# Rotary products of six tiles in one row, and the order of lowering, rounding and taps around a loop over heads

### What does this kernel compute?

```python
proj = h @ p['w_in']
q_a, c_raw, pe_raw, glu_a, glu_b = jnp.split(proj, cuts, axis=-1)
q = (rms_norm(q_a, p['g_q_a']) @ p['w_q_b']).reshape(B, S, N_HEADS, QK_NOPE + QK_ROPE)
c_new = rms_norm(c_raw, p['g_kv_a'])        # 256 latent channels
pe_new = rope(pe_raw, pos)                  # 32 channels, the rotary key
...
s = (q_lat . c_keys + q_pe . pe_keys) * ATTN_SCALE      # 8 heads, 1024 keys
s = jnp.where(pos[:, None] >= k_pos[None, :], s, NEG_INF)
pr = jax.nn.softmax(s, axis=-1)
...
u = glu_a * jax.nn.sigmoid(glu_b)
cv, new_buf = causal_dwconv(u, conv_buf, p['w_dw'], p['b_dw'])   # 31 taps, 512 channels
cv = jax.nn.silu(layer_norm(cv, p['g_cln'], p['b_cln']))
out = jnp.concatenate([attn, cv], axis=-1) @ p['w_out']
...
m = rms_norm(mem, p['g_mem']); k = m @ p['w_xk']; v = m @ p['w_xv']   # memory tokens
```

### Which lines change?

1. The rotary products of far tiles 0 to 5 are no longer made one tile at a time behind the third to the eighth tile, but all six behind the latent products of the sixth. Tiles 6 and 7 stay behind the pass.
2. In the loop over heads, heads 2 and 6 lose their special order: `lower` now comes before `find_top` of the next head, and the exponential before the copy of the memory product and `top_diagonal`, as for the other heads.
3. The first exponential of the loop comes behind the eviction of head 1 instead of ahead of it.
4. The rounding of the fifth memory unit (`split_hi(4)`) moves from the end of head 1's turn to head 2's, between its eviction and its exponential.
5. Of the convolution's taps, the one in the far pass (`taps(12)`) is taken out there and all later ones move up by one; in the loop, head 1's turn has two taps instead of three, and head 3's has three instead of one: two of them directly behind `find_top` and one behind `second_tops`, and with that the sum of the convolution's halves too.

```diff
--- before.py
+++ after.py
@@ -440,8 +440,9 @@
                 if k == 1:
                     queries_in()
                     fill("key2", 5)
-                if k >= 2:
-                    rotary(k - 2)
+                if k == 5:
+                    for j in range(KD - 2):
+                        rotary(j)
                 if k == 5:
                     pe.wait_ge(sem("mem_summed"), 3)
                     total("mem_total", 6, [mem_sq[:, 0, :]], N_MEM)
@@ -1127,13 +1128,16 @@
             copy_key_rope(3)
             copy_values(7)
             copy_memory(0)
-            exponential(0)
             for hd in range(HEADS):
                 if hd + 1 < HEADS:
                     evict(hd + 1)
                 if hd == 0:
+                    exponential(0)
+                if hd == 0:
                     split_hi(2)
-                if hd > 0 and hd not in (2, HEADS - 2):
+                if hd == 2:
+                    split_hi(hd + 2)
+                if hd > 0:
                     exponential(hd)
                 if hd == 5:
                     wait_freed(act, "cv_total")
@@ -1144,9 +1148,7 @@
                 copy_memory(MEM_EARLY + hd)
                 if hd + 1 < HEADS and hd not in (1, 3):
                     top_diagonal(hd + 1)
-                if hd in (2, HEADS - 2):
-                    exponential(hd)
-                if hd + 3 < MEM_MIX:
+                if hd + 3 < MEM_MIX and hd != 1:
                     split_hi(hd + 3)
                 if hd == 6:
                     sqrt(cv_rstd[:, :], "cv_var", NEAR, D_CONV)
@@ -1424,7 +1426,6 @@
             dve.wait_ge(sem("inverted"), 3)
             for k in range(0, KD, 4):
                 mem_scale(k)
-            taps(12)
             reciprocal(key_rstd[:, :], key_rstd[:, :], "x_total", "inverted")
             for l in range(KC):
                 for i in range(2):
@@ -1466,7 +1467,7 @@
                 wait_filled(dve, f"past_s{b}")
             nc.vector.tensor_reduce(s_tops[:, 0:1], ps[:, 6:8, :], mybir.AxisListType.XY, ALU.max
                                     ).then_inc(sem("s_top_parts"), 1)
-            taps(13)
+            taps(12)
             dve.wait_ge(sem("new_mask_in"), 16)
             wait_filled(dve, "s_new")
             nc.vector.tensor_tensor(probs[LOWER, PER_ROW // 2 * P:], acc("s_new", 0, DEC_S, LOWER), new_mask[:, :], ALU.add
@@ -1541,52 +1542,50 @@
                 wait_freed(dve, f"past_s{b}")
             dve.wait_ge(sem("s_exped"), 1)
             nc.vector.tensor_reduce(s_den[:, :], probs[:, :], AX_X, ALU.add).then_inc(sem("s_den_made"), 1)
-            taps(14)
+            taps(13)
             second_tops(0)
             wait_filled(dve, "new_probs")
             nc.vector.tensor_copy(new_probs_t[:, :], acc("new_probs", 0, R, slice(0, DEC_S))).then_inc(free("new_probs"), 1)
-            taps(15)
+            taps(14)
             mem_low(0)
-            taps(16, 2)
+            taps(15, 2)
             mem_low(1)
-            taps(18)
+            taps(17)
             wait_filled(dve, "s_den")
             nc.vector.reciprocal(s_inv[:, :], acc("s_den", 0, 1)).then_inc(free("s_den"), 1)
-            taps(19)
+            taps(18)
             wait_filled(dve, "o_lat")
             nc.vector.tensor_copy(o_lat[:, :, :], acc("o_lat", 0, KC * R).rearrange("p (l r) -> p l r", l=KC)
                                   ).then_inc(free("o_lat"), 1)
-            taps(20, 2)
+            taps(19, 2)
             wait_filled(dve, "s_out")
             nc.vector.tensor_copy(mix[:, 0:HEADS // 2, QUERIES:MAIN], acc("s_out", 0, HEADS // 2 * DEC_S).rearrange(
                 "p (a t) -> p a t", t=DEC_S)).then_inc(free("s_out"), 1)
-            taps(22, 2)
+            taps(21, 2)
             lower(0)
-            taps(24)
+            taps(23)
             for hd in range(HEADS):
                 if hd + 1 < HEADS:
                     evict_own(hd + 1)
-                if hd > 0 and hd not in (2, HEADS - 2):
+                if hd > 0:
                     lower(hd)
                 if hd + 1 < HEADS:
                     find_top(hd + 1)
-                if hd in (2, HEADS - 2):
-                    lower(hd)
                 if hd == 1:
-                    taps(26)
+                    taps(25)
+                if hd == 3:
+                    taps(28, 2)
+                if hd + 1 < HEADS:
+                    second_tops(hd + 1)
+                if hd == 0:
+                    taps(24)
+                if hd in (1, 2):
+                    taps(25 + hd)
                 if hd == 3:
                     taps(30)
                     dve.wait_ge(sem("tapped"), KU * CONV_W)
                     wait_filled(dve, "o_past")
                     nc.vector.tensor_tensor(cv_sum[:, :, :], cv[:, 0:2, :], cv[:, 2:4, :], ALU.add).then_inc(sem("cv_summed"), 1)
-                if hd + 1 < HEADS:
-                    second_tops(hd + 1)
-                if hd == 0:
-                    taps(25)
-                if hd == 1:
-                    taps(27, 2)
-                if hd == 2:
-                    taps(29)
                 if hd % 2 == 1 and hd >= 3:
                     take_out(hd // 2 - 1)
                 if hd == 4:
```

### What does the profiler show before the change?

One profiled execution on the slowest core, in us unless ns is written; L12 is line 12 of the kernel. 1 busy time (PEld: TensorE's weight loads), 2 busy tenths in 40 slices (PEclk: granted clock), 3 DMA queues, 4 the chain that ended last, 5 costly groups with the idle time before them and its releaser, 6 DMA issues.

```text
span 389.2 us, 7594 instructions; the slowest of 8 cores (387.0 to 389.2 us)
## 1 busy us (share of the span) xinstructions
PE 375.4 (96%) x3005; PEld 339.0 (87%) x3005; DVE 225.4 (58%) x528; ACT 149.4 (38%) x309; POOL 88.8 (23%) x90
## 2 busy tenths in 40 slices
PE   6999999999999999999999999999999999999992
PEld 6999755568798779989989989999999999999991
DVE  1166999889898787853273467074775554500004
ACT  2036780479655566485722431522111101101120
POOL 1300688042026546761210000202000000000002
PEclk9999999999999999999999999999999999999997
DMA  7999996694014511224999831878999999968971
GB/s 187 316 304 318 312 326 220 237 270 121 0 56 87 100 61 56 72 93 114 287 328 317 255 110 37 240 216 252 260 282 273 288 279 287 286 226 240 289 207 57
DMA packets 26916, 80.42 MB, mean 207 GB/s; under 512 B 5889, under 2 KB 8417, under 8 KB 26369
## 3 DMA queue, kind: packets, MB, share of 16 engines
q1 hardware_dynamic: 25970, 75.49, 65.3%
q0 software_dynamic: 912, 4.46, 3.4%
HBM read 78.79 MB, written 1.14 MB: 205 GB/s over the span
## 4 chain that ended last, share of the span: by engine, by line
PE 76%; POOL 9%; DVE 6%; issue 5%; DMA 2%; ACT 1%; SPq 0%; DVEq 0%; POOLq 0%
PE ps L314 34%; PE ps L924 10%; PE ps L363 7%; PE ps L534 5%; POOL sq L1820 4%; POOL past_lo L291 2%; PE ps L646 2%; PE ps L343 2%; POOL w_lo L291 2%; DMA ring<-in_front 2%; DVE cv L1371 2%; PE ps L548 1%; PE ps L387 1%; PE ps L487 1%; PE ps L608 1%
## 5 line engine op out<-in xcount | busy, mean ns | idle before, releaser
L314 PE MATMUL ps<-h,ring 128*128 128x138 f32 (+2 forms) x928 | 111.8, 282 | 0.9 <-issue 0.8
L314 PEld LDWEIGHTS ps<-h,ring 128*128 128x128 f32 x928 | 110.7, 189 | 1.6 <-issue 1.0
L1371 DVE SCALAR_TENSOR_TENSOR cv<-u,vecs,cv 128x168 f32<-128x168 f32 x120 | 43.0, 422 | 0.1
L924 PE MATMUL ps<-hid,ring 128*128 128x136 f32 x352 | 40.9, 279 | 0.0
L924 PEld LDWEIGHTS ps<-hid,ring 128*128 128x128 f32 x352 | 40.8, 190 | 0.0
L1254 DVE RECIPROCAL inv_root<-root 128x138 f32<-128x138 f32 (+1 forms) x4 | 4.1, 1014 | 57.4 <-ACT root L935 57.4
L1240 ACT ACTIVATE act_g<-fconv 128x128 f32<-128x128 f32 (+1 forms) x44 | 9.0, 251 | 62.3 <-DVE fconv L1747 62.3
L1833 POOL TENSOR_TENSOR sq<-sq 128x138 f32<-128x138 f32 (+1 forms) x18 | 9.1, 507 | 90.1 <-ACT sq L1164 90.1
L1783 POOL DMA_INDIRECT lat_t<-in_cache_t,lat_rows x16 | 21.7, 1354 | 29.1 <-DMA far<-in_far_t 25.1
L1164 ACT ACTIVATE sq<-ps 128x138 f32<-128x138 f32 (+1 forms) x24 | 6.8, 285 | 50.3 <-PE ps L924 35.2
L363 PE MATMUL ps<-far,ring 128*128 128x432 f32 x64 | 24.8, 534 | 0.0
(11 more groups left out here) (318 smaller groups left out, 750.1 us busy)
## 6 DMA issues: line engine op xcount, KB each, us to landing
ring<-in_units SPq DMA_DIRECT2D x119, 512.0 KB, 6.1
far<-in_far_t SPq DMA_DIRECT2D x8, 432.0 KB, 13.8
ring<-in_front SPq DMA_DIRECT2D x3, 512.0 KB, 7.1
mem_v<-in_mem_t SPq DMA_DIRECT2D x1, 1024.0 KB
xk_s<-in_cache_k_t SPq DMA_DIRECT2D x1, 1024.0 KB, 9.6
xv_s<-in_cache_v_t SPq DMA_DIRECT2D x1, 1024.0 KB, 13.2
ring<-in_front SPq DMA_DIRECT2D x2, 256.0 KB, 4.0
uk_t<-in_w_uk_t SPq DMA_DIRECT2D x1, 512.0 KB
```

Of the source, the lines that this page charges most:

```text
L314: mm = nc.tensor.matmul(acc(name, 0, width), w[:, k, :], src[:, k, at:at + width], start=k == order[0], stop=k == order[-1])
L924: mm = nc.tensor.matmul(acc(name, 0, OUT), weights(DOWN_AT + n)[:, b, :], hid[:, k, :], start=k == 0, stop=k == KF - 1)
L1371: nc.vector.scalar_tensor_tensor(to, of, scale, to, ALU.mult, ALU.add).then_inc(sem("tapped"), 1)
```

### How fast was the old version?

| | before |
|---|---|
| device time, median of 3 runs | 414.44 us (414.22 to 414.7) |
| the profiled execution, its own time | 391.03 us |
| its span on the slowest core | 389.2 us (the 8 cores: 387.0 to 389.2) |
| granted TensorE clock, mean per core | 0.992 to 0.996 of full speed |
| TensorE matmuls busy | 375.4 us, 96% |
| VectorE busy | 225.4 us, 58% |
| ScalarE busy | 149.4 us, 38% |
| GpSimd busy | 88.8 us, 23% |
| pass over the far tiles, on TensorE | 37.6 to 75.6 us of the span |
| loop over heads, on TensorE | 114.3 to 174.4 us |

### What did the forecast say?

TensorE was taken to bound the far pass and the loop over heads. Rotary row -0.9, three waits -0.4, -0.9 and -0.5, new wait +0.8 gave -1.9 us: 412.6 us, range 411.6 to 414.2.

### What happened to the run time?

Run time went up by 1.1%.

The changed kernel is slower: by the runs of both kernels that lie side by side, its time is 1.0112 times that of before, 95% interval 1.0097 to 1.0127, or 4 to 5 us. On that comparison's scale the kernel before takes 390.8 to 391.65 us and the changed one 395.3 to 395.8 us.

The account below looks back on a forecast made before the run.

Parts of the forecast that it names:

- three short waits: Loop over heads: TensorE's only gaps, 0.4 us for a maximum, 0.9 us for a lowering, 0.7 us for a low part.
- a rotary set in a row: Far pass: three sets in one row take 1.33 us, 0.44 each, against 0.67 us for a lone set.
- no new wait: Far pass: the far tiles have been scaled by 54.3 us, before the pass needs them, so the row adds no wait.
- Its way to a slower time: Loop over heads: VectorE and GpSimd held up, each turning waits about 0.7 us for its maximum, 415.4 us; slower 0.06.
- Four rotary sets in a row instead of alone: Far pass: four sets between latent products join a row, 4 x 0.23 = 0.9 us less.
- head 1's maximum: Loop over heads: turning head 1's tops waits 0.4 us; eviction ahead of the exponential starts the maximum earlier, removing it.
- head 2's lowering: Loop over heads: turning head 3's tops waits 0.9 us; lowering first and one tap less ahead of it remove that.
- the ninth memory unit: Loop over heads: waits 0.7 us for its low part; rounding comes 1 us earlier, 0.5 us counted as gain.
- The new wait in head 4's turn: Loop over heads: TensorE comes 0.9 us earlier against 0.3 us of slack for the maximum; some 0.8 us come back.
- The loop together: Loop over heads: gains of 0.4, 0.9 and 0.5 us against 0.8 us of new wait, 1.0 us less.
- The sum: Whole kernel, all on TensorE's path: -0.9 - 0.4 - 0.9 - 0.5 + 0.8 = -1.9 us.

### Why was the prediction wrong?

**The main cause.** The six rotary sets in one row make the loss, and they make it on two cores. The row put into the kernel before by itself made it 1.4% slower (1.0107 to 1.0172), with cores 1 and 3 at 393.0 and 392.2 us and the other six at 386.0 to 387.6; with the rotary products put back behind each tile, and all else of the change left in, the time was that of before (0.9998, 0.9979 to 1.0017). In the changed kernel TensorE stands in fits behind the row on cores 1 and 3: the 16 records of `q_latent` take 5.75 us there instead of 1.85, with no wait of the program between them, and then the granted clock is at its lower level, 1.2 GHz, from 67 to 74 us. The pass over the far tiles, from the third tile on, took 32.03 and 32.39 us on these cores instead of 27.60 and 27.50. With GpSimd's gathers held back until behind `q_latent`, the same row and `q_latent` ran at full speed on all eight cores.

**What lies under it, as far as the runs show.** TensorE and ScalarE of these cores start work late, with nothing to wait for, from about 64 to 71 us, while the gathers run. In the kernel before it was so already, and hidden: ScalarE was 4.5 to 4.6 us late on cores 1 and 3, and TensorE 0.75 us late once, at 70.61 us on core 1. In that kernel TensorE has, at each tile, 8 latent records of 0.36 us for 10 short ones, and loses 0.7 to 0.8 us on these cores; the row puts 60 records, some 0.044 us apart, in a piece. With `q_latent` one tile further on, the fits were still there and the loss was 0.67% (1.0067), so the row is enough by itself, and `q_latent` behind it adds to it.

ScalarE's delay alone can cost as much: with two rows of three sets, on another chip, `q_latent` had no gap, but ScalarE was 6.02 us late on core 7, TensorE waited 2.8 us for what hung on it, and the kernel was 1.06% slower.

That this is the loading of instructions is not shown, but would fit what is seen: no semaphore, a regular step of 0.75 us, two engines at the same time. The Trainium skill, "Runtime: NRT & Kernel Launch", section "Instruction fetch mechanics", says that each sequencer fetches its instructions in blocks of 16 KiB by a DMA queue of its own while it executes, and that the engine's pace of issue hides this. The profile of core 1 shows one packet of 16 KB, on the queue that I take for TensorE's, at 58.2 us and the next only at 80.8, so the fits don't stand at the arrival of a block, and the packets give no support for a late block. If this is fetching, the hiding did not hold here: `q_latent` took 3.9 us longer on core 1. What exactly is late stays open, and so does why it is cores 1 and 3 (5 and 7 on another chip), and whether it takes the gathers' own packets. A busy DMA alone is not enough: with all eight rotary sets behind the pass the row ran without a gap, on a core of that other chip on which ScalarE had just been 2.80 us late, beside packets of 16 KB that took 0.88 of the DMA engines' time.

**The step that failed.** The prediction said that TensorE "has work without a gap but for three short waits", priced a rotary set in a row at 0.44 us from a row of three at 74.3 us, and counted 0.9 us less for the pass, with "no new wait". So it assumed that a product that waits for nothing costs the same wherever it stands. On cores 1 and 3 that step failed: the pass became 4.4 and 4.9 us longer. It asked whether the far tiles were ready (they were), but not whether short records can follow each other as fast from 61 us on, beside the gathers. Its rows come from core 1, one of the two, and that trace held two signs: ScalarE idle for 5.79 us ahead of `q_lat`, with its input long complete, and six records of TensorE that started 0.75 us behind the two ahead of them, for nothing that the profile shows. Its way to a slower time, 415.4 us through the later rounding and the taps, named another part of the change, one that by itself cost nothing (0.9998).

**The clock's part.** In the changed kernel the fall on core 1 comes 3 us after the first late record, so it follows the fits and isn't their cause, and it adds about 1.6 us on the tile behind (8 records in 4.7 instead of 3.1 us). With all eight rotary sets behind the pass a single gap of 1.1 us stood ahead of the fall on three of six cores, and the other three kept the clock. The Trainium skill, "TensorE: Matmul & The Clock Gate", part 1, says that the array's clock is gated by how busy TensorE has been, between half and full rate; the trace agrees (1.00 up to 67 us and then 0.50 on core 1; from 65.5 to 67.0 us TensorE was busy for 0.56 us).

**The terms of the sum, on core 7, which has neither fits nor half clock.**

- Four rotary sets in a row instead of alone, forecast 0.9 us less: the pass went from 26.78 to 25.78 us, so 1.0 less, and the same on cores 4 to 6. Right there; on cores 0 and 2 small gaps left 0.25 and 0.45 us of it, and on cores 1 and 3 it became the loss.
- The waits for head 1's maximum (0.4), head 2's lowering (0.9) and the ninth memory unit (0.7): all three are gone, as forecast (0.5 had been counted of the last).
- The new wait in head 4's turn, forecast 0.8 us: it is 1.2. VectorE's tap between `second_tops` of head 3 and its next eviction took 4.32 us for four instructions on cores 0 and 7, beside GpSimd's sums and split, and not the 1.3 us that was counted. With the added taps of head 3's turn VectorE then came to `take_out` at 146.80 us on core 0, 2.6 us after its input was complete, and had no pause until that maximum.
- The loop together, forecast 1.0 us less: 65.38 to 64.80, so 0.6 less on this core and 0.3 to 0.6 on all eight. Right way, about half the size.
- The sum, forecast 1.9 us less: 1.6 on core 7, 1.4 on cores 4 to 6. But the time is that of the slowest core, and on cores 1 and 3 the pass came out 5.4 and 5.9 us above what 1.0 us less would have made of it.

### What carries over to other kernels?

Putting short matmuls together saved 0.25 us a set here where nothing came late, and cost 4 to 5 us in all on two cores where something did. Ahead of such a row, look at what the engines of every core do at that time, and take idle time that no wait explains, on whatever engine, as a sign that a dense row may not run at the price read elsewhere. Forecast for the slowest of the cores: a gain of 1.4 to 1.6 us on four cores was worth nothing against the loss on two. And a short gap ahead of a busy stretch can cost several times its length through the clock (with a gap of 1.1 us the three cores on which the clock fell took about 3 to 6 us longer than the three on which it did not).

### What did the runs show of the hardware that was not expected?

- ScalarE idle for 2.8 to 6.5 us with its input complete and nothing to wait for, on cores 1 and 3, or 5 and 7 on another chip, while gathers run; 0.04 or 0.05 us on all cores with the gathers held back.
- TensorE starting short matmuls in fits 0.75 us or twice that apart on these cores, beside small gaps of 0.2 us on cores 0 and 2 and none on cores 4 to 7 of that chip.
- Four VectorE instructions that took 1.3 us together elsewhere taking 4.32 us beside GpSimd's elementwise work, 2.5 us of it the last one.
- After the same gap of 1.1 us the clock fell on three of six cores, where it ended at 63.2 to 64.0 us, and not on the other three, where it ended at 61.5 to 62.1.
